# Router chain, split and attention order of a one-core diffusion block

## What was changed

In the router the running count of ties (five doubling steps of a copy and an add) becomes one `tensor_tensor_scan` for each half of the tokens, which starts from the number of greater ones. One of two operations that strike out the groups goes. TensorE computes the counts ahead of the places, now both in a row (`ps[:, 4, 0:32]`) and, by eight products with the mask as weights, in a column (`ps[:, 4, 32:64]`), and the table is transposed as soon as it is filled, beside the block sort. The first subtraction of the split goes from VectorE to GpSimd, and the second signals once. In the attention, group 17 is summed right behind group 16 into another bank, group 18 one slot earlier, and the reciprocal of `rconv` stands ahead of `invert(0)`.

```diff
@@ -363,7 +363,7 @@
 
         ATT_GROUP, OUT_GROUP = 16, 20
         ACC_STEPS = (0, 4, 4, 4, 4, 0, 0, 0)
-        SUM_IN = {1: 17, 7: 18}
+        SUM_IN = {6: 18}
         OUT_SUM_AT = {1: 19, 2: 20, 3: 21, }
 
 
@@ -560,7 +560,7 @@
                     sp.wait_ge(sh_gate, 2)
                 elif s == 3:
                     sp.wait_ge(hT_full, 8)
-                    sp.wait_ge(split_ready, 4)
+                    sp.wait_ge(split_ready, 3)
                 elif s == 2:
                     sp.wait_ge(sh_up, 2)
                 elif s == 4:
@@ -660,6 +660,10 @@
 
             power(stat[:, 10:12])
 
+            for t in range(2):
+                pool.wait_ge(split_act, t + 1)
+                nc.gpsimd.tensor_tensor(xh[:, t, :], xh[:, t, :], parts[0][:, t, :], ALU.subtract).then_inc(split_ready, 1)
+
             pool.wait_ge(gain_in, 16)
             for n in range(4):
                 pool.wait_ge(fin_h, 2 * n + 2)
@@ -713,6 +717,11 @@
 
                 mod_sum(n)
                 mm(ps[:, 5, :], ones, part[:, n % 2, :], True, True).then_inc(mod_cols, 1)
+
+            def second_sum(n):
+
+                pe.wait_ge(acc_done, 16 * (n - 8) + 16)
+                mm(ps[:, 4, :], ones, part[:, n % 2, :], True, True).then_inc(mod_cols, 1)
 
             def last_sums():
                 for n in (22, 23):
@@ -968,6 +977,8 @@
                 pe.wait_ge(pT_out, 4 * (h // 2) + 3 + h % 2)
                 if h:
                     pe.wait_ge(o_out, h)
+                else:
+                    pe.wait_ge(modT_done, ATT_GROUP + 2)
                 for k in range(4):
                     ins = mm(ps[:, 4, 0:T], vtok[:, k, 128 * h:128 * h + 128], pT[:, h % 2, k, :], k == 0, k == 3)
                 ins.then_inc(o_full, 1)
@@ -980,6 +991,7 @@
             scores(1)
             pe.wait_ge(mean_wide, 3)
             mod_sum_wide(ATT_GROUP)
+            second_sum(ATT_GROUP + 1)
             for j in range(SLOTS):
                 for n in (2 * j, 2 * j + 1):
                     pe.wait_ge(p_ready, n + 1)
@@ -1094,24 +1106,29 @@
                 if ks[-1] == KC - 1:
                     ins.then_inc(sh_up if i else sh_gate, 1)
 
-            shared_up(0, 0)
+            shared_up(0, 0, range(0, 11))
             pe.wait_ge(mask_ready, 1)
+            for t in range(2):
+                mm(ps[:, 4, 0:32], ones, mask[:, t, :], t == 0, t == 1)
+            for t in range(2):
+                for q in range(4):
+                    ins = mm(ps[32 * q:32 * q + 32, 4, 32:64], mask[:, t, :], ones[:, 0:32], t == 0, t == 1)
+            ins.then_inc(rank_full, 1)
             mm(ps[:, 5, 0:32], before, mask[:, 0, :], True, True)
             mm(ps[:, 5, 32:64], ones, mask[:, 0, :], True, False)
-            mm(ps[:, 5, 32:64], before, mask[:, 1, :], False, True)
-            mm(ps[:, 5, 64:96], ones, mask[:, 0, :], True, False)
-            mm(ps[:, 5, 64:96], ones, mask[:, 1, :], False, True).then_inc(rank_full, 1)
-            shared_up(0, 1, range(0, 8))
+            mm(ps[:, 5, 32:64], before, mask[:, 1, :], False, True).then_inc(rank_full, 1)
+            shared_up(0, 0, range(11, 13))
             pe.wait_ge(sort_in, 1)
             nc.tensor.transpose(ps[:, 6, 0:128], vrow[:, :], ident).then_inc(sort_full, 1)
-            shared_up(0, 1, range(8, 10))
+            shared_up(0, 0, range(13, 15))
             pe.wait_ge(sort_in, 2)
             mm(ps[:, 7, 0:128], tblT, blocks, True, True)
             mm(ps[:, 7, 128:192], ones, sums, True, True).then_inc(sort_full, 1)
-            shared_up(0, 1, range(10, KC))
+            shared_up(0, 0, range(15, KC))
+            shared_up(0, 1)
             shared_up(1, 0)
             shared_up(1, 1, range(0, 10))
-            pe.wait_ge(split_ready, 4)
+            pe.wait_ge(split_ready, 3)
             pe.wait_ge(sh_silu, 2)
             gather(0, (0, 1))
             shared_up(1, 1, range(10, KC))
@@ -1897,9 +1914,9 @@
                     accumulate(ATT_GROUP + 2, 0, aslot, (i // 4,), (i % 4,))
 
             maxima(0)
+            root_inverse_wide(rconv)
             invert(0)
             invert(1)
-            root_inverse_wide(rconv)
             done = 0
             for j in range(SLOTS):
                 ahead, count = j + 1 < SLOTS, ACC_STEPS[j]
@@ -1917,11 +1934,11 @@
                 done += count
                 if j == 0:
                     gate_out(ATT_GROUP)
+                    gate_out(ATT_GROUP + 1, 4)
                 elif j - 1 in SUM_IN:
                     gate_out(SUM_IN[j - 1])
                 V.scalar_tensor_tensor(out=oT[:, 8 + j, :], in0=oT[:, 8 + j, :], scalar=vecT[:, V_OC + j:V_OC + j + 1],
                                        in1=rconv, op0=ALU.mult, op1=ALU.mult).then_inc(oc_ready, 1)
-            gate_out(SUM_IN[SLOTS - 1])
             head_out(HEADS - 2)
             head_out(HEADS - 1)
 
@@ -1991,11 +2008,6 @@
             link(V.tensor_reduce(tiny[:, 104:112].rearrange("p (t g) -> p t g", t=2), above, AX.X, ALU.add))
 
             link(V.tensor_scalar(tiny[:, 112:120], tiny[:, 104:112], 1.5, -BIG, ALU.is_gt, ALU.mult))
-            gm = tiny[:, 104:112]
-            link(V.tensor_scalar(gm, tiny[:, 104:112], 1.5, None, ALU.is_lt))
-            link(V.tensor_tensor(sel[:, :, :].rearrange("p t (g e) -> p t g e", g=NG),
-                                 sel[:, :, :].rearrange("p t (g e) -> p t g e", g=NG),
-                                 gm.rearrange("p (t g) -> p t g", t=2).unsqueeze(3).to_broadcast([P, 2, NG, 8]), ALU.mult))
             link(V.tensor_tensor(sel[:, :, :].rearrange("p t (g e) -> p t g e", g=NG),
                                  sel[:, :, :].rearrange("p t (g e) -> p t g e", g=NG),
                                  tiny[:, 112:120].rearrange("p (t g) -> p t g", t=2).unsqueeze(3)
@@ -2004,51 +2016,58 @@
             for t in range(2):
                 ins = V.max(top8[:, 8 + t, :], sel[:, t, :])
             link(ins)
+            def mark(ins):
+
+                steps[0] += 1
+                ins.then_inc(v_step, 1)
+                return steps[0]
+
+            last_ = [top8[:, 8 + t, TOP_K - 1:TOP_K] for t in range(2)]
+            ties, seen, greater = scan[:, 0, :, :], scan[:, 1, :, :], tiny[:, 120:122]
             for t in range(2):
-                last_ = top8[:, 8 + t, TOP_K - 1:TOP_K]
-                V.tensor_scalar(mask[:, t, :], sel[:, t, :], last_, None, ALU.is_gt)
-                ins = V.tensor_scalar(scan[:, 0, t, :], sel[:, t, :], last_, None, ALU.is_equal)
+                ins = V.tensor_scalar(mask[:, t, :], sel[:, t, :], last_[t], None, ALU.is_gt)
+            masked = mark(ins)
+            for t in range(2):
+                V.tensor_scalar(ties[:, t, :], sel[:, t, :], last_[t], None, ALU.is_equal)
+            ve.wait_ge(v_step, masked)
+            link(V.tensor_reduce(greater, mask[:, :, :], AX.X, ALU.add))
+            for t in range(2):
+                ins = V.tensor_tensor_scan(seen[:, t, :], ones[:, 0:NE], ties[:, t, :], greater[:, t:t + 1], ALU.mult, ALU.add)
             link(ins)
-            V.tensor_copy(sel[:, :, :], scan[:, 0, :, :])
-            link(V.tensor_reduce(tiny[:, 120:122], mask[:, :, :], AX.X, ALU.add))
-            for n, d in enumerate((1, 2, 4, 8, 16)):
-                a, b = scan[:, n % 2, :, :], scan[:, (n + 1) % 2, :, :]
-                V.tensor_copy(b[:, :, 0:d], a[:, :, 0:d])
-                link(V.tensor_tensor(b[:, :, d:NE], a[:, :, d:NE], a[:, :, 0:NE - d], ALU.add))
-            link(V.tensor_tensor(scan[:, 1, :, :], scan[:, 1, :, :], tiny[:, 120:122].unsqueeze(2).to_broadcast([P, 2, NE]),
-                                 ALU.add))
-            link(V.tensor_scalar(scan[:, 1, :, :], scan[:, 1, :, :], TOP_K + 0.5, None, ALU.is_lt))
-            link(V.tensor_tensor(sel[:, :, :], sel[:, :, :], scan[:, 1, :, :], ALU.mult))
+            link(V.scalar_tensor_tensor(out=sel[:, :, :], in0=seen, scalar=TOP_K + 0.5, in1=ties, op0=ALU.is_lt, op1=ALU.mult))
             V.tensor_tensor(mask[:, :, :], mask[:, :, :], sel[:, :, :], ALU.add).then_inc(mask_ready, 1)
             ve.wait_ge(mask_ready, 1)
+
+
+            cnt, own = rtmp[:, 6 * NE:7 * NE], rtmp[:, 7 * NE:7 * NE + 1]
+            fewer, equal, both = scan[:, 1, 0, :], scan[:, 1, 1, :], rtmp[:, 8 * NE:10 * NE]
+            slots0 = vrow[:, 0:64].rearrange("p (t e) -> p t e", t=2)
             link(V.tensor_tensor(comb[:, :, :], sig[:, :, :], mask[:, :, :], ALU.mult))
             link(V.tensor_reduce(tiny[:, 124:126], comb[:, :, :], AX.X, ALU.add))
-            link(V.reciprocal(tiny[:, 126:128], tiny[:, 124:126]))
+            scaled = mark(V.reciprocal(tiny[:, 126:128], tiny[:, 124:126]))
+            ve.wait_ge(rank_full, 1)
+            copied = mark(V.tensor_copy(rtmp[:, 6 * NE:7 * NE + 1], ps[:, 4, 0:NE + 1]))
+            ve.wait_ge(v_step, scaled)
             for t in range(2):
```

(40 more changed lines are left out.)

## The program it belongs to

```python
# attention: 8 heads, 256 queries, 512 keys (context + latent)
s = (einsum(qn, kn) + einsum(qr, kr)) * ATTN_SCALE
pr = softmax(s); o = einsum(pr, v)
...
h_new = h_x + ga_x * merge_head_groups(o_mla, o_conv, p)     # norms, concat, @ w_out
h_new = h_new + gf_x * moe_ffn(modulated_norm(h_new, ...), p)

def route(xf, w_router, bias):                # 32 experts in 4 groups
    s = sigmoid(xf @ w_router)
    sel = s + bias
    gscore = top_k(sel by group, 2)[0].sum(-1)
    _, gidx = top_k(gscore, 2)                # 2 groups stay
    _, idx = top_k(where(emask, sel, -inf), 4)   # ties: the lower index
    w = take_along_axis(s, idx)
    return idx, w / w.sum() * 2.5

# every expert: silu(x @ gate) * (x @ up) * weight @ down; plus one shared expert
```

## Where the time went without the edit

| | before |
|---|---|
| median of 3 runs | 1092.87 us (1092.33 to 1093.38) |
| profiled execution: own time / span | 1090.56 / 1088.6 us |
| PE busy | 1003.5 us (92%) |
| DVE / ACT / POOL busy | 551.2 / 225.3 / 23.9 us |
| granted clock of PE | 0.981 |
| moved by DMA | 380.39 MB, mean 349 GB/s |
| PE busy of 40 us, 380 to 420 us | 37.60 us, DMA 153 GB/s |
| 540 to 550 us | PE 8.98 of 10 us, DMA 0 GB/s |
| 550 to 560 us | PE 10.00 of 10 us, DMA 79 GB/s |
| 560 to 570, 570 to 580 us | PE 10.00 of 10 us, DMA 352 GB/s each |
| 600 to 640, 640 to 700 us | DMA 406, 407 GB/s |
| end of the mask / start of the order copy, on DVE | 549.00 / 555.29 us |
| split on DVE | 556.74 us, 4.49 us for two, and 563.30 us, 4.50 us for two |
| POOL, 512 columns of float32 | 1.27 us |

### One profiled run, no edit

One profiled execution on the slowest core, in us unless ns is written; L12 is line 12 of the kernel. 1 busy time (PEld: TensorE's weight loads), 2 busy tenths in 40 slices (PEclk: granted clock), 3 DMA queues, 4 the chain that ended last, 5 costly groups with the idle time before them and its releaser, 6 DMA issues.

```text
span 1088.6 us, 15430 instructions
## 1 busy us (share of the span) xinstructions
PE 1003.5 (92%) x5980; PEld 558.5 (51%) x6003; DVE 551.2 (51%) x1088; ACT 225.3 (21%) x453; POOL 23.9 (2%) x33
## 2 busy tenths in 40 slices
PE   3999999999999899999999999979899898998985
PEld 2544488888875355444585554433343343343421
DVE  3100387775765674885472426534346344445434
ACT  5311020000002471000420303311222213213213
POOL 1000010000002001000000000000000000000002
PEclk9999999999999999999999999998899898999998
DMA  9999999999874747998659999999999999999995
GB/s 357 392 389 390 364 337 364 377 363 328 289 280 155 270 139 246 387 326 306 225 176 387 405 409 407 408 408 407 409 409 406 408 407 409 409 407 409 409 407 200
DMA packets 158653, 380.39 MB, mean 349 GB/s; under 512 B 10530, under 2 KB 44144, under 8 KB 157424
## 3 DMA queue, kind: packets, MB, share of 16 engines
q1 hardware_dynamic: 158576, 379.35, 92.6%
HBM read 377.22 MB, written 2.10 MB: 348 GB/s over the span
## 4 chain that ended last, share of the span: by engine, by line
PE 69%; DMA 13%; SPq 8%; DVE 5%; issue 2%; ACT 2%; ACTq 0%; POOL 0%; DVEq 0%; POOLq 0%
PE ps L674 67%; DMA ring<-in_w_exp_down 9%; SPq L549 5%; DMA ring<-in_w_mod 3%; SPq L544 2%; DVE part L1687 2%; DMA qkv<-in_w_mod 1%; SPq L555 1%; DMA ring<-in_w_exp_up 1%; DVE xres L2169 1%; PE ps L989 0%; DVE tiny L1881 0%; PE ps L756 0%; ACT nreg L1500 0%; ACT ring L1493 0%
## 5 line engine op out<-in xcount | busy, mean ns | idle before, releaser
L674 PE MATMUL ps<-nreg,ring 128*128 128x256 f32 (+2 forms) x1312 | 304.7, 396 | 2.3 <-issue 1.3
L674 PEld LDWEIGHTS ps<-nreg,ring 128*128 128x128 f32 (+1 forms) x1312 | 242.8, 189 | 61.8 <-issue 28.6
L1687 DVE SCALAR_TENSOR_TENSOR part<-ring,csT,part 128x512 f32<-128x512 f32 x232 | 174.7, 753 | 11.4 <-DMA ring<-in_w_mod 0.9
L674 PE MATMUL ps<-ring,nreg 128*32 128x512 f32 (+1 forms) x1344 | 173.4, 599 | 3.5 <-DMA ring<-in_w_exp_up 3.5
L674 PE MATMUL ps<-ring,conv 128*32 128x512 f32 (+2 forms) x688 | 106.0, 673 | 23.0 <-DMA ring<-in_w_exp_down 22.9
L674 PE MATMUL ps<-ring 128*128 128x512 f32 x256 | 110.7, 592 | 0.0
L674 PEld LDWEIGHTS ps<-ring,nreg 128*32 128x32 f32 (+1 forms) x1344 | 48.6, 114 | 111.1 <-issue 111.0
L2169 DVE TENSOR_TENSOR xres<-xres,ps 128x512 f32<-128x512 f32 x96 | 62.0, 683 | 42.9 <-PE ps L674 42.9
L674 PEld LDWEIGHTS ps<-ring 128*128 128x128 f32 x256 | 48.6, 190 | 60.4 <-issue 60.0
L674 PEld LDWEIGHTS ps<-ring,conv 128*32 128x32 f32 (+2 forms) x688 | 30.3, 127 | 89.6 <-issue 85.3
L674 PE MATMUL ps<-pick,qnT 128*128 128x128 bf16 x384 | 67.0, 220 | 2.1 <-DMA ring<-in_w_exp_up 2.1
(11 more groups left out here) (287 smaller groups left out, 853.1 us busy)
## 6 DMA issues: line engine op xcount, KB each, us to landing
ring<-in_w_mod SPq DMA_DIRECT2D x78, 1024.0 KB, 11.0
ring<-in_w_exp_gate SPq DMA_DIRECT2D x128, 512.0 KB, 13.1
ring<-in_w_exp_up SPq DMA_DIRECT2D x128, 512.0 KB, 15.1
ring<-in_w_exp_down SPq DMA_DIRECT2D x128, 512.0 KB, 14.2
ring<-in_w_in SPq DMA_DIRECT2D x12, 2048.0 KB, 12.6
ring<-in_w_out SPq DMA_DIRECT2D x8, 2048.0 KB, 10.2
ring<-in_w_mod SPq DMA_DIRECT2D x3, 2048.0 KB, 17.8
ring<-in_w_in SPq DMA_DIRECT2D x3, 1664.0 KB, 16.4
```

The source lines that it names most:

```text
L674: return nc.tensor.matmul(o, l, r, start=start, stop=stop)
L1687: ins = V.scalar_tensor_tensor(out=out_, in0=w_, scalar=scale, in1=acc_, op0=ALU.mult, op1=ALU.add)
```

## Forecast, written ahead of the run

Behind the router the expert stream, about 407 GB/s, was taken to bound the kernel, which ends earlier only by what that stream gains. 1092.87 - 3.1 (attention) + 1.5 (late stream) = 1091.3 us, range 1088.4 to 1094.3.

## Measured

Run time went up by 0.63%.

The kernel after took 1100.53 us (median of 4 runs, 1099.52 to 1101.43), the one before beside it 1093.12 us. The ratio of the runs is 1.0063, with a 95% interval of 1.005 to 1.0076 (the quotient of the two medians is 1.0068): slower by 7.4 us, where 1.6 us less than 1092.87 us was forecast. The range given ended at 1094.3 us.

A forecast was written before the change was run, and what follows sets the result against it.

The forecast's parts named there:

- GpSimd's subtraction is hidden unless it slows VectorE: Router: the split's first subtraction on GpSimd, put at 5 us each, adds no time unless it slows VectorE.
- the strongest way to a slower kernel: Router: GpSimd stretches the chain, tensor engine waits 2 us more, attention gives 1; about 1095.4 us; slower by over 0.2%: 0.16.
- The attention gives 3.1 us: Attention: the reciprocal moved up and the sums for groups 17 and 18 moved together save 3.1 us.
- The reciprocal: Attention: moved up, the wide reciprocal runs while VectorE awaits the first exponentials, saving 1.3 us.
- the sums: Attention: sums for groups 17 and 18 go into tensor engine idle time before first transposes and at slot seven, 0.9 us each.
- The mask comes 2.4 us and the order 3 us earlier: Router: mask some 2.4 us and order about 3 us earlier, but slot two is freed only by the tensor engine's progress.
- The eight more products and new waits cost 1.35 us: Router, tensor engine: eight products 1.2 us, with small new waits 1.35 in all; expert stream restarts with lag, 1.5 us late.

## Afterwards

### Why the prediction was wrong

The main cause of the measured outcome: GpSimd's two subtractions of 2048 columns ran beside the router's chain and held VectorE for 3.79 and 4.03 us in two operations that else take 0.2 us; the tensor engine waited 7.70 us for the router's mask instead of 0.42, and in that wait its granted clock fell to 0.50, where it stayed until 557 us. With this subtraction back on VectorE, and all else of the change kept, the kernel took 1090.20 instead of 1100.53 us. With the subtraction moved to GpSimd in the kernel before, and nothing else changed, the kernel took 1102.9 instead of 1093.0 us. With it on GpSimd, but held back until the order of the experts was out, the new kernel took 1091.02 us.

The Trainium skill says it under "SBUF — State Buffer", section "Who interferes with whom": VectorE and GpSimd share one pair of ports, and whichever comes second fully blocks for the whole instruction. By the same section of the Trainium skill, a VectorE instruction with two inputs in SBUF contends there with a GpSimd instruction that reads SBUF, and so can a `tensor_scalar`, in the modes that use both pairs of ports. The second held operation, an addition, has two inputs in SBUF; the first is a `tensor_scalar` with one, and no row shows the mode that it ran in. By that rule an operation held so waits until GpSimd's is over; the trace agrees: the held operations end about 0.04 and 0.09 us after GpSimd's, and with pieces of 128 columns none took 4 us. The same section counts reductions among what never contends: 0.19 us beside GpSimd's subtraction.

The steps one by one:

- *GpSimd's subtraction is hidden unless it slows VectorE.* This step failed. The likeliest case put nothing for it. It was named as the strongest way to a slower kernel, but with a chance of 0.16 in all and at 1095.4 us: a wait of 2 us, as of a chain that is stretched. It isn't stretched, it stands until GpSimd's instruction is over, and 8 us of GpSimd's work cost 7.3 us more of wait. GpSimd's own pace wasn't at fault: each subtraction took 4.06 us, where 5 were put. Nor did the price have the clock: with products put into the wait, so that only the idle time went, the kernel took 2.8 us less.
- *The attention gives 3.1 us.* Right in kind, somewhat too large: alone the new attention order gave 2.5 us (1093.0 to 1090.5; the interval, 1.2 to 3.9, has 3.1 in it too, and it is the traces that decide). In the trace of the kernel after the router starts 2.33 us earlier, though the attention had begun 0.14 us later. The reciprocal gave its 1.3 (the second transposes start at 373.41 instead of 374.58 us, and 0.14 us are to be added for the later start), the sums about 0.7 and 0.5 instead of 0.9 each. Where group 17's sum went, the added gate addition stood ahead on VectorE, and the first head's copy came 1.84 us earlier while the tensor engine was 2.20 us ahead; where group 18's went, a gap of some 0.3 us opened behind the last transposes. Nothing behind the attention took it back, as forecast.
- *The mask comes 2.4 us and the order 3 us earlier, and this is worth nothing, since the tensor engine's own shared-expert products free slot 2 of the expert loads.* Right where VectorE isn't held: with the split on VectorE the mask came 4.75 us after the router's first addition instead of 7.07, and the order 4.5 us earlier than with the old chain and the same attention. The times were 1090.20 and 1090.54 us all the same: slot 2's first load started at 572.32 and 572.04 us, and by 580 us both had moved nearly the same, 8.73 and 8.87 MB.
- *The eight more products and new waits cost 1.35 us, and 1.5 us in the time.* Too large, and the term wasn't worked out rightly either: the eight products were put at 1.2 us by the pace of the five old rank products, but those held the engine 1.14 us, 0.23 each, which makes 1.8 us for eight. The new ones give only 32 rows by 32 columns each; all eight, 16 records, held the engine 0.26 us at full clock, and the first expert product came 0.29 us later. The new chain cost nothing that can be measured.

With the steps sized by the runs: from 1093.0 us the attention takes 2.5, the new chain, within the noise, 0.3, and GpSimd's subtraction adds 9.9 as measured in the old chain, which makes 1100.1 us, beside 1100.53 measured.

### What to carry to other kernels

Before a piece of VectorE's work goes to GpSimd, look at what VectorE does at that time, not at whether GpSimd is free: a long GpSimd instruction can cost a chain of tiny ones its whole length, and again at the next. Put it where nobody waits for VectorE (held back until the order was out, the kernel took 1091.0 us, near the 1090.2 with VectorE doing it), or cut it small (in pieces of 128 columns, 1093.4 us). Where a short chain ahead of a long stream is shortened, look first for what else frees the stream's next buffer.

### What the runs showed of the hardware

- A VectorE operation on 8 columns (a comparison with two constants, one input) was held as long as one with two inputs. In pieces of 128 columns, GpSimd's subtraction had maxima, reductions and reciprocals of VectorE at 0.29, 0.20 and 0.17 us, as if alone, and most of those with a scalar at about 0.4 instead of 0.2 us each; two such on 8 and 64 columns took their usual 0.17 and 0.20 us.
- After the first hold VectorE got that one operation through, and its next was held for GpSimd's second instruction: 3.79 us, then 4.03. With the subtractions behind the order it got one more through, in 0.18 us, between holds of 3.80 and 3.95.
- In the kernel after the granted clock fell within 7.70 us of idle time and was 0.50 from 550 to 557 us. With the subtraction in pieces it was 0.50 from 548 to 550 us too, after an idle time of only 1.71 us: the tensor engine had been busy for 0.45 of the 2 us from 544 us on, and for all of the next 2. With the time filled by products it stayed 1.00. The Trainium skill has the lower clock after idleness in "TensorE: Matmul & The Clock Gate", "Part 1: The HAM clock gate"; the trace of the kernel after agrees, with 0.50.
- Eight products of 32 output rows by 32 columns, which go in turn to the four groups of 32 rows, held the engine 0.26 us (16 records), while two products with 128 output rows (four records) held it 0.56 us just ahead of them.
